# A Mamba-2 and sliding-window attention trunk on eight cores: after block 0, x and B of a group turned token-major by DMA

## The chip, the cores and the metric

One Trainium2 chip, all eight cores. Each core computes one of the eight sequences of the batch and exchanges nothing with the others. The metric is the device time of the slowest core in microseconds (us), the median of the runs shown.

## The reference, cut to what matters

Two layers over 2048 tokens of width 1024. Layer 1 is a Mamba-2 mixer and a gated FFN with a causal convolution; layer 2 is sliding-window attention and another such FFN. The change is in the mixer. Its middle, per chunk of 256 tokens in the reference (the kernel takes 128):

```python
xBC = jax.nn.silu(causal_dwconv(xBC, conv_w, conv_b))
xs, Bm, Cm = jnp.split(xBC, [SSM_INNER, SSM_INNER + SSM_GROUPS * SSM_STATE], axis=-1)
...
xd = (x * dt[..., None]).reshape(b, c, L, g, e, p)
cb = jnp.einsum("bclgn,bcsgn->bclsg", Cc, Bc)
w = cb[..., None] * decay
y_diag = jnp.einsum("bclsge,bcsgep->bclgep", w, xd)
states = jnp.einsum("bclgn,bclge,bclgep->bcgepn", Bc, decay_to_end, xd)
...
y_off = jnp.einsum("bclgn,bcgepn->bclgep", Cc, prev) * jnp.exp(a_cum)[..., None]
```

There are eight groups, each with one B and one C of 128 states and four heads of 64 channels of x. `y_diag` sums over source tokens s, `states` too: both need x, and `states` needs B, with the tokens on the partitions, the axis over which TensorE sums.

## The kernel before

**Blocks.** The 2048 tokens are four blocks (`b`) of 512. For each block run the mixer (eight groups `g`), the first FFN, the attention and the second FFN. The mixer of block b+1 runs between the FFN and attention work of the blocks before it. Activations lie feature-major in SBUF: 128 features on the partitions, 512 tokens beside each other.

**Orders written by hand.** Each of the five engines has one instruction stream, woven (`weave`) from small programs (Python generators) by the string of its name in `ORDER`: each letter lets one of them go one step further. On PE `i` is the in-projection, `s` the groups' steps, `f` the FFN, `a` the attention. The strings come from a planner with costs and due times, which are not in the kernel. An engine works strictly in its order; every wait is a semaphore reached by a named event (`x_tr`, `x_a`, ...).

**One group before the change.** The in-projection gives six chunks of 128 features (x0, x1, B, C, z0, z1). ScalarE and VectorE convolve the first four (L1143, L1547), and SiLU (L1167) leaves them in `xcb` and `BCb`, two buffers each by g % 2. Then on TensorE: `cb`, C times B in four 128x128 products (L767); `xtr`, eight 128x128 transposes of x into a PSUM bank (L774); `btr`, four of B (L781); `seg`, the decay exponents in twice two products (L791) from `SL` and `SR`, whose rows come by DMA (L2055, L2057). After each, ScalarE empties the bank: `CBb` (L1191), `xtok` (L1198), `Btok` (L1205), `Wt` with exp (L1212). VectorE multiplies `Er` (a DMA's copy of decays, L2065) into `Cs` (L1573), `xtok` by the step sizes into `xE` (L1583) and `CBb` into `Wt` (L1588). TensorE makes the four chunk `states` from `Btok` and `xE` (L804), VectorE and GpSimd carry them on (L1601, L1896), ScalarE copies them (L1227), and `ssd_out` on TensorE makes y from `Wt`, `xtok`, `Cs` and the states (L823). A group norm follows (L834, L1238, L1246, L1625).

**Banks and buffers.** The helper `solo(b, first, other)` names a bank: in block 0 each step has a bank of its own (3, 4, 5), after block 0 `cb`, `xtr`, `btr`, both `seg` and the group norm go through bank 2 (`seg` with bank 3), and the states and y through 2 and 3 too. `pe.bank(bk, event)` waits until the bank's last user is read out. In block 0 odd groups work in lent buffers in `uF`; afterwards there is one set, so that `xtok` can be overwritten only once the y of the group before is done, and `Btok` only after its states.

**Queues.** All DMAs but the casts are issued on SP's queue, in the order of its string: weight loads for two rings of five slots (`copies_in`, L2011, letters `m` and `f`), the copies of freshly cast weights out to HBM (`copies_out`, L2020, `v` and `c`), the decay rows (`d`), Er (`e`), x, positions and the results. GpSimd issues the casting loads of weights (L1882), each of which waits until the slot's last tile was read and, if it was cast, copied out.

## Time and profile before

| | |
|---|---|
| median of 3 runs | 1930.6 us (1930.58, 1930.60, 1935.92) |
| the profiled execution | 1934.42 us, span of its slowest core 1932.9 us |
| spans of the eight cores | 1915.9 to 1932.9 us |
| granted TensorE clock | 0.978 to 0.983, both dies alike |
| TensorE, VectorE, ScalarE busy | 92%, 70%, 62% |
| chain of work that ended last | PE 63%, DMA 13%, DVE 8%, issue 8%, ACT 7% |
| DMA rings, by tenths of their share | 9 or more until about 480 us, then 2 to 9 |

The span runs from the first to the last instruction of the slowest core. L774 is line 774 of the kernel; L711 is the line of all products with weights in the in-projection and the FFN, a helper's line, L911 that of the FFN's second matrix. The rings' share is the mean busy share of the 16 DMA engines; it can read slightly over 1.

### The profile page before, as it was taken

The numbers are of one execution on the slowest core, as the hardware profiler recorded it, in microseconds if no ns is written. First come the engines' busy times: TensorE is split into PE (matmuls) and PEld (weight loads), VectorE is DVE, ScalarE is ACT, GpSimd is POOL, SyncE is SP. The second block draws the span as 40 slices with busy tenths as digits, with TensorE's granted clock in tenths as the row PEclk, the third lists the DMA queues.
The fourth block names the chain that finished last, engine by engine and source line by source line (L and its number), as shares of the span: only waits on it lengthen the run. The fifth ranks groups of instructions, "written<-read, shape, count | busy, mean of one in ns | idle before, by whom it ended". The sixth has DMA issues, their size and how long they took to land.

```text
span 1932.9 us, 33188 instructions; the slowest of 8 cores (1915.9 to 1932.9 us)
## 1 busy us (share of the span) xinstructions
PE 1775.4 (92%) x9838; PEld 826.4 (43%) x10024; DVE 1354.4 (70%) x2029; ACT 1199.2 (62%) x1852; POOL 204.0 (11%) x428
## 2 busy tenths in 40 slices
PE   5687899998999999999899899899979998999999
PEld 2333444444434444444433444444434434443444
DVE  5699588997788647877677765577847765674462
ACT  4688757767767456675758566456556655674430
POOL 1222112211101210100100211101000000000000
PEclk9899999999999999999999999999989998999999
DMA  9999989989726876555855999976532632442444
GB/s 192 197 218 200 219 200 210 227 218 217 147 84 167 156 136 183 157 191 159 180 137 168 216 210 222 236 212 193 156 106 88 196 104 98 140 144 99 153 158 147
DMA packets 112077, 330.51 MB, mean 171 GB/s; under 512 B 14752, under 2 KB 33312, under 8 KB 111904
## 3 DMA queue, kind: packets, MB, share of 16 engines
q1 hardware_dynamic: 90016, 249.02, 41.6%
q0 software_dynamic: 21888, 79.37, 25.8%
q8 instruction: 86, 1.41, 0.3%
q14 instruction: 87, 0.71, 0.1%
HBM read 341.32 MB, written 66.39 MB: 211 GB/s over the span
## 4 chain that ended last, share of the span: by engine, by line
PE 63%; DMA 13%; DVE 8%; issue 8%; ACT 7%; SPq 0%; DVEq 0%; POOL 0%; ACTq 0%; POOLq 0%
PE ps_ps L711 35%; PE ps_ps L911 11%; DMA sb_ring_fw<-w 6%; PE ps_ps L867 5%; DMA w<-sb_ring_fw 4%; PE ps_ps L1044 2%; DVE sb_maccw L1547 2%; PE ps_ps L706 1%; DMA sb_ring_mw<-w 1%; PE ps_ps L823 1%; PE ps_ps L1019 1%; PE ps_ps L1001 1%; DMA as_scr<-sb_Btok 1%; PE ps_ps L967 1%; PE ps_ps L791 1%
## 5 line engine op out<-in xcount | busy, mean ns | idle before, releaser
L711 PE MATMUL ps_ps<-sb_hF,sb_ring_fw 128*128 128x512 bf16 x2406 | 549.1, 379 | 7.5 <-issue 1.6
L711 PE MATMUL ps_ps<-sb_hM,sb_ring_mw 128*128 128x512 bf16 x1484 | 354.3, 382 | 26.6 <-DVE sb_maccw L1547 7.6
L711 PEld LDWEIGHTS ps_ps<-sb_hF,sb_ring_fw 128*128 128x128 bf16 x2464 | 235.6, 98 | 287.5 <-issue 19.1
L1664 DVE SCALAR_TENSOR_TENSOR sb_faccw<-ps_ps,sb_cst,sb_faccw 128x512 f32<-128x512 f32 x352 | 260.3, 748 | 95.5 <-ACT sb_faccw L1310 80.5
L911 PE MATMUL ps_ps<-sb_ring_fw,sb_uF 128*128 128x512 bf16 x1371 | 314.9, 379 | 13.1 <-DMA sb_ring_fw<-w 10.2
L1547 DVE SCALAR_TENSOR_TENSOR sb_maccw<-ps_ps,sb_cst,sb_maccw 128x512 f32<-128x512 f32 x336 | 247.7, 747 | 43.2 <-ACT sb_maccw L1143 29.1
L711 PEld LDWEIGHTS ps_ps<-sb_hM,sb_ring_mw 128*128 128x128 bf16 x1536 | 144.2, 98 | 204.9 <-issue 52.5
L1310 ACT ACTIVATE sb_faccw<-ps_ps,sb_cst 128x512 f32<-128x512 f32 x176 | 134.8, 774 | 140.9 <-PE ps_ps L711 139.6
L911 PEld LDWEIGHTS ps_ps<-sb_ring_fw,sb_uF 128*128 128x128 bf16 x1408 | 133.5, 98 | 174.4 <-issue 24.3
L1678 DVE TENSOR_TENSOR sb_uF<-sb_uF,ps_ps 128x512 bf16<-128x512 bf16 x176 | 117.1, 681 | 39.2 <-PE ps_ps L711 31.2
L1323 ACT ACTIVATE sb_uF<-sb_faccw 128x512 bf16<-128x512 f32 x176 | 99.4, 620 | 34.1 <-DVE sb_faccw L1664 33.6
L1143 ACT ACTIVATE sb_maccw<-ps_ps,sb_cst 128x512 f32<-128x512 f32 x112 | 85.8, 773 | 53.7 <-PE ps_ps L711 53.5
L867 PE MATMUL ps_ps<-sb_ring_mw,sb_ybuf 128*128 128x512 bf16 x499 | 116.1, 384 | 3.3 <-DVE sb_ybuf L1625 1.6
L1896 POOL TENSOR_TENSOR sb_stmp<-sb_prevF,sb_cdec 128x256 f32<-128x256 f32 x112 | 75.5, 674 | 339.8 <-DVE sb_prevF L1601 327.4
L1882 POOL DMA_DIRECT2D sb_ring_fw<-w x119 | 64.9, 546 | 355.3 <-DMA w<-sb_ring_fw 141.0
L1689 DVE TENSOR_TENSOR sb_xR<-sb_xR,ps_ps 128x512 f32<-128x512 f32 x64 | 42.8, 683 | 71.5 <-PE ps_ps L911 71.5
L1227 ACT ACTIVATE sb_mid<-sb_prevF 128x256 bf16<-128x256 f32 x96 | 39.7, 414 | 79.7 <-DVE sb_prevF L1601 79.7
L1601 DVE TENSOR_TENSOR sb_prevF<-sb_stmp,ps_ps 128x256 f32<-128x256 f32 x112 | 46.7, 417 | 50.2 <-POOL sb_stmp L1896 32.5
L867 PEld LDWEIGHTS ps_ps<-sb_ring_mw,sb_ybuf 128*128 128x128 bf16 x512 | 49.9, 99 | 64.3 <-issue 8.7
L711 PE MATMUL ps_ps<-sb_hM,sb_ring_fw 128*128 128x512 bf16 x345 | 75.8, 379 | 0.4
L1212 ACT ACTIVATE sb_Wt<-ps_ps 128x1024 bf16<-128x1024 f32 x56 | 56.9, 1021 | 23.4 <-PE ps_ps L791 23.0
L1420 ACT ACTIVATE sb_maccw<-ps_ps 128x1024 bf16<-128x1024 f32 x32 | 32.6, 1018 | 39.2 <-PE ps_ps L1005 39.1
(263 smaller groups left out, 2458.7 us busy)
## 6 DMA issues: line engine op xcount, KB each, us to landing
sb_ring_fw<-w SPq DMA_DIRECT2D x165, 512.0 KB, 4.6
sb_ring_fw<-w POOLq DMA_DIRECT2D x119, 512.0 KB, 10.9
sb_ring_mw<-w SPq DMA_DIRECT2D x116, 512.0 KB, 8.5
w<-sb_ring_fw SPq DMA_DIRECT2D x76, 512.0 KB, 11.0
sb_ring_mw<-w POOLq DMA_DIRECT2D x32, 512.0 KB, 10.5
w<-sb_ring_mw SPq DMA_DIRECT2D x32, 512.0 KB, 10.4
sb_Er<-er_scr SPq DMA_DIRECT2D x28, 512.0 KB, 9.4
sb_xR<-x SPq DMA_DIRECT2D x16, 512.0 KB, 11.1
```

The source lines that it names most:

```text
L711: last = e.matmul(ps[:, bk, :], w[:, kc, :], src[:, kc, :], start=(kc == 0), stop=(kc == 7))
L867: mm = e.matmul(ps[:, bk, :], ybuf[:, k, t * 128:(t + 1) * 128], w[:, k % 4, :], start=(k == 0), stop=(k == 15))
L911: mm = e.matmul(ps[:, bk, :], uF[:, k, t * 128:(t + 1) * 128], w[:, m % 4, :], start=(k == 0), stop=(k == NFC - 1))
L1143: e.activation(acc[:, i, 3:TB + 3], ps[:, bk, :], AF.Identity, bias=C("cb", j), scale=C("cw0", j)).then_inc(*c_acc.by(b, g, i))
L1212: e.activation(Wt[:, 2 * q2:2 * q2 + 2, :], ps[:, b0:b0 + 2, :], AF.Exp).then_inc(*wt_a.by(b, g, q2))
L1310: e.activation(faccw[:, j % 4, 2:TB + 2], ps[:, bk, :], AF.Identity, bias=C(f"fcb{l}", j), scale=C(f"fcw{l}_0", j)).then_inc(*g_acc.by(b, ...
L1323: e.activation(uF[:, j, :], facc[:, j % 4, :], AF.Silu).then_inc(*g_sil.by(b, l, j))
L1547: e.scalar_tensor_tensor(v, ps[:, bk, :], C(f"cw{k}", j), v, OP.mult, OP.add).then_inc(*tap_v.by(b, g, i, k - 1))
L1664: e.scalar_tensor_tensor(v, ps[:, bk, :], C(f"fcw{l}_{k}", j), v, OP.mult, OP.add).then_inc(*gtap_v.by(b, l, j, k - 1))
L1678: e.tensor_tensor(uF[:, j, :], uF[:, j, :], ps[:, bk, :], OP.mult).then_inc(*u_v.by(b, l, j))
L1882: e.dma_start(out=ring_sb[r][:, slot, 0:n], in_=w32_d[TILE[key[1:]]][:, 0:n]).then_inc(*cast_in[r][slot].by(j))
L1896: e.tensor_tensor(buf(b, g, "stmp").rearrange("p (h d) -> p h d", d=64), prevF[:, gs].rearrange("p (h d) -> p h d", d=64), cdec[:, t, 4 * ...
```

## The change

In blocks 1 to 3 TensorE's `xtr` and `btr` and ScalarE's `xtok` and `btok` copies are gone. In their place SP gets a program `turns` (letter `k`, 48 steps): two transposing DMAs of 128 partitions x 512 from `xcb` into `xtok`, one from `BCb` into `Btok`, of 128 KB each, with the waits that the copies had. Whoever waited for `x_a` or `b_a` waits for the DMAs' semaphores, and SiLU waits for them before it overwrites `xcb` and `BCb` two groups on. Block 0 keeps its steps. All five order strings are others, in block 0 too; of these the beginning of SP's is shown.

```diff
     "SP": """
-xvvvvddvedvdvvvveddvevedxdvvvveedvvvvdexdevvvvxxvvvvvmvvmvvmmcdcccmmcemdddmccmmmdccemecdcccmdcccmdemmmccccmmedaccmmecccm
-cmmeddcccmmmmmceccttcttmmmmammmdmmddmmmmmemdddmmmeefddmemoommfffmfofffefooooffmmefffdffffffxmmxxffffoeffdmammfffdfemmfff
-mmttxttcccccmmmmamcmdmmdmmcmmmecdcccmddmcmceccccccccccccecdcccmmccdmmceccmccccocdccmmcffcfdfffffmfoemmooffmoomfffexxffff
...
+xvvvvddvdevdvvvvdedvveexddvvvvveevvxdddevvvvvexxvvvvvmvvmccdmcecvvdmcmmmddmkkmcmcmeddcckkecccmmmccmkkdcccedkkmcccmmmmekk
+acccdemkkmccecmmdckkcmmmdekcccktmtmccttmmmmammmmmmmmdkemmdmdddkkkedmdkkeemmfffkkmmffffoommmmffddeooffmkkffffeokxmfmkmoff
+fooxxeffdfffakdxmffkfefmmmmfffffkktmtttccccmmmaccccmmmmdmedmmdmmcddcckkmmmecccckkcccccccmdedccccmkccckmmcccmcccemcckckoo
...
@@ -309,6 +309,10 @@
 ATT_BEFORE = {(0, 1): 0, (1, 1): 1}
 
 GROUPS = product(range(NBLK), range(8))
+
+
+GROUPS_PE = [(b, g) for b, g in GROUPS if b == 0]
+GROUPS_DMA = [(b, g) for b, g in GROUPS if b > 0]
 
 
 def lent_set(b, g):
@@ -531,8 +535,8 @@
     cd_mm = event("cd_mm", RB)
     in_mm = event("in_mm", product(RB, R8, range(6)))
     cb_mm = event("cb_mm", GROUPS)
-    x_tr = event("x_tr", GROUPS)
-    b_tr = event("b_tr", GROUPS)
+    x_tr = event("x_tr", GROUPS_PE)
+    b_tr = event("b_tr", GROUPS_PE)
     sg_mm = event("sg_mm", product(RB, R8, R2))
     y_mm = event("y_mm", product(RB, R8, R2))
     st_mm = event("st_mm", product(RB, R8, R4))
@@ -562,8 +566,8 @@
     c_acc = event("c_acc", product(RB, R8, R4))
     sil = event("sil", product(RB, R8, range(6)))
     cb_a = event("cb_a", GROUPS)
-    x_a = event("x_a", GROUPS)
-    b_a = event("b_a", GROUPS)
+    x_a = event("x_a", GROUPS_PE)
+    b_a = event("b_a", GROUPS_PE)
     wt_a = event("wt_a", product(RB, R8, R2))
     pb_a = event("pb_a", product(RB, R8, R4))
     sq_a = event("sq_a", product(RB, R8, R2))
@@ -620,6 +624,8 @@
     xst_d = [event(f"xst{p}", [(b, t) for b in range(2, NBLK) for t in (p, p + 2)], 16) for p in R2]
     erw, alw, asw = ([event(f"{n}{p}", range(p, NBLK, 2), 16) for p in R2] for n in ("erw", "alw", "asw"))
     er_in = [event(f"er{p}", [(b, g) for b in RB for g in range(p, 8, 2)], 16) for p in R2]
+    x_in = event("xt", [(b, g) for b, g in GROUPS_DMA for _ in R2], 16)
+    b_in = event("bt", GROUPS_DMA, 16)
     row_in = [event(f"row{p}", [(b, g) for b in RB for g in range(p, 8, 2) for _ in range(6)], 16) for p in R2]
     pos_in = event("posd", RB, 16)
     bo_in = event("bod", RB, 16)
@@ -673,6 +679,18 @@
             return p_mm.of(b, 3 + 2 * rest[0])
         h, k = divmod(rest[0], 2)
         return w_mm.of(b, 3, h) if k else w_rel.of(b, h)
+
+    def x_ready(b, g):
+        return (x_a if b == 0 else x_in).of(b, g)
+
+    def b_ready(b, g):
+        return (b_a if b == 0 else b_in).of(b, g)
+
+    def x_read(b, g):
+        return (x_tr if b == 0 else x_in).of(b, g)
+
+    def b_read(b, g):
+        return (b_tr if b == 0 else b_in).of(b, g)
 
     def in_banks(b):
         return [0, 1, 2] if b == 0 else [0, 1]
@@ -767,20 +785,19 @@
                 last = e.matmul(ps[:, bk, sl], Bg[:, sl], Cg[:, sl])
             last.then_inc(*cb_mm.by(b, g))
             yield "cb", b, g
-            bk = solo(b, 4, 2)
-            pe.bank(bk, x_a.of(b, g))
-            for t in R4:
-                for c in R2:
-                    last = e.transpose(psb(bk)[:, t * 256 + c * 128:t * 256 + (c + 1) * 128],
-                                       xcb[:, g % 2, c, t * 128:(t + 1) * 128], ident)
-            last.then_inc(*x_tr.by(b, g))
-            yield "xtr", b, g
-            bk = solo(b, 5, 2)
-            pe.bank(bk, b_a.of(b, g))
-            for t in R4:
-                last = e.transpose(psb(bk)[:, t * 128:(t + 1) * 128], Bg[:, t * 128:(t + 1) * 128], ident)
-            last.then_inc(*b_tr.by(b, g))
-            yield "btr", b, g
+            if b == 0:
+                pe.bank(4, x_a.of(b, g))
+                for t in R4:
+                    for c in R2:
+                        last = e.transpose(psb(4)[:, t * 256 + c * 128:t * 256 + (c + 1) * 128],
+                                           xcb[:, g % 2, c, t * 128:(t + 1) * 128], ident)
+                last.then_inc(*x_tr.by(b, g))
+                yield "xtr", b, g
+                pe.bank(5, b_a.of(b, g))
+                for t in R4:
+                    last = e.transpose(psb(5)[:, t * 128:(t + 1) * 128], Bg[:, t * 128:(t + 1) * 128], ident)
+                last.then_inc(*b_tr.by(b, g))
+                yield "btr", b, g
             for q2 in R2:
                 b0 = solo(b, (3, 5)[q2], 2)
                 pe.wait_ge(*row_in[g % 2].of(b, g))
@@ -796,7 +813,7 @@
 
             xE, Btok = buf(b, g, "xE"), buf(b, g, "Btok")
             pe.wait_ge(*xe_v.of(b, g))
-            pe.wait_ge(*b_a.of(b, g))
+            pe.wait_ge(*b_ready(b, g))
             for t in R4:
                 bk = y_bank(b, t // 2)
                 if t % 2 == 0:
@@ -808,7 +825,7 @@
             Wt, Cs, xtok = (buf(b, g, n) for n in ("Wt", "Cs", "xtok"))
             pe.wait_ge(*wc_v.of(b, g, 1))
             pe.wait_ge(*cs_v.of(b, g, 1))
-            pe.wait_ge(*x_a.of(b, g))
+            pe.wait_ge(*x_ready(b, g))
             pe.wait_ge(*pb_a.of(b, g, 2))
             pe.wait_ge(*(pb_a.of(b - 1, g, 3) if b > 0 else zero_v.of(1)))
             for j in R2:
@@ -1158,10 +1175,10 @@
                             if n >= 2:
                                 pb, pg = GROUPS[n - 2]
                                 if i < 2:
-                                    act.wait_ge(*x_tr.of(pb, pg))
+                                    act.wait_ge(*x_read(pb, pg))
                                     act.wait_ge(*y_v.of(pb, pg, 1, 0))
                                 else:
-                                    act.wait_ge(*b_tr.of(pb, pg))
+                                    act.wait_ge(*b_read(pb, pg))
                                     act.wait_ge(*cs_v.of(pb, pg, 1))
                             dst = xcb[:, g % 2, i, :] if i < 2 else BCb[:, g % 2, i - 2, :]
                             e.activation(dst, acc[:, i, 0:TB], AF.Silu).then_inc(*sil.by(b, g, i))
@@ -1190,20 +1207,21 @@
                     act.wait_ge(*alw[b % 2].of(b))
                 e.activation(CBb, ps[:, solo(b, 3, 2), :], AF.Copy).then_inc(*cb_a.by(b, g))
                 yield "cb", b, g
-                act.wait_ge(*x_tr.of(b, g))
-                if p is not None:
-                    act.wait_ge(*y_mm.of(*p, 1))
-                if g == 0:
-                    act.wait_ge(*tok_mm.of(b))
-                e.activation(flat(xtok), psb(solo(b, 4, 2)), AF.Copy).then_inc(*x_a.by(b, g))
-                yield "xtok", b, g
-                act.wait_ge(*b_tr.of(b, g))
-                if p is not None:
-                    act.wait_ge(*st_mm.of(*p, 3))
-                if g == 0:
-                    act.wait_ge(*asw[b % 2].of(b))
-                e.activation(flat(Btok), psb(solo(b, 5, 2))[:, 0:512], AF.Copy).then_inc(*b_a.by(b, g))
-                yield "btok", b, g
+                if b == 0:
+                    act.wait_ge(*x_tr.of(b, g))
+                    if p is not None:
+                        act.wait_ge(*y_mm.of(*p, 1))
+                    if g == 0:
+                        act.wait_ge(*tok_mm.of(b))
+                    e.activation(flat(xtok), psb(4), AF.Copy).then_inc(*x_a.by(b, g))
+                    yield "xtok", b, g
+                    act.wait_ge(*b_tr.of(b, g))
+                    if p is not None:
+                        act.wait_ge(*st_mm.of(*p, 3))
+                    if g == 0:
+                        act.wait_ge(*asw[b % 2].of(b))
+                    e.activation(flat(Btok), psb(5)[:, 0:512], AF.Copy).then_inc(*b_a.by(b, g))
+                    yield "btok", b, g
                 for q2 in R2:
                     b0 = solo(b, (3, 5)[q2], 2)
                     act.wait_ge(*sg_mm.of(b, g, q2))
@@ -1574,7 +1592,7 @@
                                     OP.mult).then_inc(*cs_v.by(b, g, q2))
                     yield "cs", b, g, q2
                     if q2 == 0:
-                        dve.wait_ge(*x_a.of(b, g))
+                        dve.wait_ge(*x_ready(b, g))
                         dve.wait_ge(*tok_v.of(b))
                         if p is not None:
                             dve.wait_ge(*st_mm.of(*p, 3))
@@ -2066,6 +2084,24 @@
                             .unsqueeze(0).to_broadcast([128, 4, TB])).then_inc(*er_in[g % 2].by(b, g))
                 yield "fetch", b, g
 
+        def turns():
+            for b, g in GROUPS_DMA:
+                p = group_before(b, g)
+                Btok, xtok = buf(b, g, "Btok"), buf(b, g, "xtok")
+                sp.wait_ge(*sil.of(b, g, 1))
+                sp.wait_ge(*y_mm.of(*p, 1))
+                if g == 0:
+                    sp.wait_ge(*tok_mm.of(b))
+                for c in R2:
+                    e.dma_start(out=xtok[:, :, c * 128:(c + 1) * 128], in_=xcb[:, g % 2, c, :], transpose=True).then_inc(*x_in.by(b, g))
+                yield "xturn", b, g
+                sp.wait_ge(*sil.of(b, g, 2))
+                sp.wait_ge(*st_mm.of(*p, 3))
+                if g == 0:
+                    sp.wait_ge(*asw[b % 2].of(b))
+                e.dma_start(out=Btok, in_=BCb[:, g % 2, 0, :], transpose=True).then_inc(*b_in.by(b, g))
+                yield "bturn", b, g
+
         def att_loads():
             for b in RB:
                 if b < NBLK - 1 or True:
@@ -2089,7 +2125,7 @@
                         yield "store", b, h, t
 
         weave(ORDER["SP"], x=loads(), t=stream_x(), m=copies_in("m"), f=copies_in("f"), v=copies_out("m"), c=copies_out("f"),
-              d=decay_rows(), e=decay_fetch(), a=att_loads(), o=stores())
+              d=decay_rows(), e=decay_fetch(), a=att_loads(), o=stores(), k=turns())
         for t in R4:
             sp.wait_ge(*out_st[t].of(NBLK - 1, 1))
         for r in "mf":
```

## Rows read from the trace of the kernel before

**Rows 1.** Page, part 1: busy time of each engine over the span.
```profile
PE 1775.4 (92%) x9838; PEld 826.4 (43%) x10024; DVE 1354.4 (70%) x2029; ACT 1199.2 (62%) x1852; POOL 204.0 (11%) x428
```

**Rows 2.** Busy time by stretch: us, busy us by engine, clock, DMA share, GB/s.
```profile
core 6: us, PE busy (x) PEld busy (x) DVE busy (x) ACT busy (x) POOL busy (x), PEclk, DMA share, GB/s
0.00:255.00 255.00, 184.14 (x1174) 91.02 (x1195) 191.96 (x288) 174.88 (x285) 52.00 (x97) 0.95 0.96 208
255.00:480.00 225.00, 210.87 (x1270) 101.09 (x1292) 193.27 (x298) 159.08 (x249) 41.30 (x84) 1.00 0.91 214
540.00:925.00 385.00, 376.88 (x2101) 174.32 (x2141) 281.79 (x431) 244.47 (x372) 43.32 (x99) 1.00 0.61 157
1000.00:1395.00 395.00, 372.46 (x2077) 170.77 (x2115) 278.44 (x424) 247.53 (x373) 46.74 (x97) 1.00 0.80 197
1100.00:1250.00 150.00, 139.68 (x764) 64.81 (x777) 91.87 (x140) 83.60 (x130) 22.18 (x46) 1.00 1.02 228
```

**Rows 3.** TensorE in order of time, group 2 of block 1: start, us, line.
```profile
322.45 0.25 PE L823 MATMUL ps_ps<-sb_Cs,sb_mid 128*64 128x128 bf16 x2
...
329.78 0.61 PE L774 MATMUL ps_ps<-sb_cm,sb_xcb 128*128 128x128 bf16 x8
330.22 1.89 PE L711 MATMUL ps_ps<-sb_hM,sb_ring_mw 128*128 128x512 bf16 x7
331.95 0.39 PE L781 MATMUL ps_ps<-sb_cm,sb_BCb 128*128 128x128 bf16 x4
332.17 1.89 PE L711 MATMUL ps_ps<-sb_hF,sb_ring_fw 128*128 128x512 bf16 x8
```

**Rows 4.** The x transposes' line L774: op, count, ns min/median/max, starts.
```profile
L774 PE MATMUL ps_ps<-sb_cm,sb_xcb x256: 216/219/314, 50.0 to 1380.6; 128*128 128x128 bf16 x128
```

**Rows 5.** The x copy's line L1198: count, ns min/median/max.
```profile
L1198 ACT ACTIVATE sb_xtok<-ps_ps x28: 1002/1019/1024, 55.4 to 1381.7; 128x1024 bf16<-128x1024 bf16 x28
```

**Rows 6.** The B copy's line L1205, same columns.
```profile
L1205 ACT ACTIVATE sb_Btok<-ps_ps x28: 577/597/602, 57.8 to 1383.8; 128x512 bf16<-128x512 bf16 x28
```

**Rows 7.** TensorE's waits, 255 to 480 us: releaser, us, times, longest.
```profile
PE ps_ps L834 <- ACT sb_Wt L1212: 1.9, 1, 1.9
PE ps_ps L791 <- ACT sb_Btok L1205: 0.9, 1, 0.9
```

**Rows 8.** TensorE's waits, 1000 to 1395 us, same columns.
```profile
PE ps_ps L711 <- ACT sb_ybuf L1172: 4.3, 2, 3.1
...
PE ps_ps L774 <- ACT sb_CBb L1191: 0.6, 1, 0.6
```

**Rows 9.** VectorE, group 2 of block 1: its multiplication into xE.
```profile
337.24 1.22 DVE L1583 TENSOR_TENSOR sb_xE<-sb_xtok,sb_tokS 128x1024 bf16<-128x1024 bf16 x1
```

**Rows 10.** DMA issues, 255 to 480 us: count, KB, median us to landing.
```profile
sb_ring_fw<-w POOLq DMA_DIRECT2D x29, 512.0 KB, 13.1
w<-sb_ring_fw SPq DMA_DIRECT2D x28, 512.0 KB, 9.0
...
sb_Er<-er_scr SPq DMA_DIRECT2D x7, 512.0 KB, 9.5
sb_maccw<-x SPq DMA_DIRECT2D x2, 512.0 KB, 18.2
```

**Rows 11.** The fetch of Er, L2065: SP's ns min/median/max; landings.
```profile
L2065 SPq DMA_DIRECT2D sb_Er<-er_scr x28: 366/374/587, 46.2 to 1371.4; - x28
...
DMA to landing us min/median/max: 4.3/9.5/21.8
```

**Rows 12.** The decay rows into SL, L2057: SP's ns min/median/max.
```profile
L2057 SPq DMA_DIRECT2D sb_SL<-as_scr x64: 752/762/989, 59.5 to 1365.4; - x64
```

**Rows 13.** The x copy's line L1198 between 1100 and 1250 us: count, ns, starts.
```profile
L1198 ACT ACTIVATE sb_xtok<-ps_ps x3: 1013/1016/1023, 1102.8 to 1206.8; 128x1024 bf16<-128x1024 bf16 x3
```

**Rows 14.** The same line between 255 and 480 us.
```profile
L1198 ACT ACTIVATE sb_xtok<-ps_ps x8: 1012/1023/1024, 268.7 to 468.0; 128x1024 bf16<-128x1024 bf16 x8
```

**Rows 15.** Who waited for the B copy's line L1205, 1000 to 1395 us.
```profile
  PE ps_ps L791: 0.9, 1
```

More of the change, by code:

```diff
@@ L249 @@
+ffffssssslhllllllssslllllshsssssssssssllllllllllllllllllllllll""",
     "SP": """
[L250 to L253 removed]
@@ L255 @@
+ffffffmmfffffmmmffffmffaffffmmmmffffffffffffffffoffffofffffoffffooooffofffffffffffffffffffoooooooo""",
 }
```

92 lines of the change are left out of this document (45 added, 47 removed).

## The prediction

> **What bounds the kernel now.** I read the page's first part, then the busy time by stretch, then TensorE in order of time with what it waited for, and only then VectorE, ScalarE and the DMA rings. TensorE is busy 1775.4 of 1932.9 us and ScalarE 1199.2 [rows 1]. The stretches say where the other 157.5 us lie: 70.9 in the first 255 us, which are block 0 and are not touched in substance, 14.1 in the mixer of block 1 (255 to 480), 8.1 in that of block 2 (540 to 925), 22.5 in that of block 3 (1000 to 1395) [rows 2]. The three mixer stretches are where the change acts; the granted clock is 1.00 of 2.4 GHz in each. TensorE is 94 to 98% busy there, so what leaves its queue leaves the time, as long as its next operand is there. Two other resources are near their limit: in 255 to 480 VectorE is busy 86% and the rings 0.91; in 1100 to 1250 the rings are at 1.02, without any spare, and TensorE idles 10.3 of 150 us [rows 2].
>
> **TensorE's part.** A group has eight x transposes and four B transposes: 256 of line L774 over 32 groups are eight in each [rows 4]. In order of time the eight begin at 329.78 and the next product at 330.22, so they hold TensorE 0.44 to 0.45 us; the four begin at 331.95, the next product at 332.17: 0.22 us [rows 3]. The 219 ns of one transpose [rows 4] is its passage through the pipeline and not what it costs. 24 groups x 0.67 us = 16.1 us go, all of it on the path, since products stand back to back on both sides. The Trainium skill (VectorE: DVE Perf Modes, The three transpose paths) gives TensorE 390 ns for one 128x128 transpose; by that 288 of them would free 112 us, an estimate, where the trace's spacing of 56 ns gives 16.1 us, and the trace decides.
>
> **ScalarE's part.** 24 copies of 1.02 us and 24 of 0.60 us go [rows 5, 6], 39 us. ScalarE is not the bound; they count only where TensorE waited for them or for a bank that they held. After block 0 every step of a group but the states and the outputs goes through banks 2 and 3, so that C.B, x, B and the decay products stand in a chain there. The waits that this removes are 0.9 us behind the B copy in block 1, 0.9 behind the B copy and 0.6 in front of the x transposes in block 3 [rows 7, 8, 15]: 2.4 us. Below this, nothing; above it, the waits for ScalarE that it caused only by being late, 1.9 us for Wt and 4.3 for the SiLU of z [rows 7, 8]. I take 2.4, the waits with a removed instruction as their name, and keep 0 to 8.6.
>
> **What is added: 72 transposing DMAs on SP.** No row shows one. SP's own time for one of 128 KB is bounded below by the fetch of Er, 0.37 us for 512 pieces of 1 KB [rows 11], and above by the decay rows into SL, 0.76 us for 24 pieces of 256 B [rows 12]: were it 0.76 us for every 24 pieces of 256 B, a turn with 512 would take 16.2 us. I take 0.4 us, as the fetch has the same number of pieces over the same 128 partitions; SP then issues for 27 us more over the span, beside its waits. The upper end is a rival below.
>
> **When they land.** The x turn waits for SiLU of x and for the outputs of the group before, which read the single xtok; the B turn for SiLU of B and the states. What they feed is the product xE, then the states. In group 2 of block 1 the last output product of the group before starts at 322.45 [rows 3] and xE at 337.24 [rows 9]: 14.8 us, filled with other work of the planner's order. Eight groups run at this pace, 225/8 = 28 us each [rows 2, 14]; in blocks 2 and 3 a group has 48 to 49 us, with wider gaps. Two issues of 0.4 us and a landing like that of Er, 9.5 us in this stretch [rows 10], make 10.3 us and fit. The fetch is nearest because it too goes over SP's queue into 128 partitions. Its landings run from 4.3 to 21.8 us [rows 11], so now and then a turn comes late; I take 3 us over all groups (two of the eight late by 1.5 us), between 0 and rival C's 33.6. The Trainium skill (DMA: Bandwidth & Descriptors, Anatomy of one DMA, for the GpSimd path) has about 2.0 us fixed and bytes over 436 GB/s, 2.3 us for 128 KB, an estimate; by it no turn would be late and this term would be 0. The rows of this trace are well above it because other transfers stand ahead.
>
> **The rings.** A group's three turns carry 393 KB. At 214 GB/s with 0.91 of the rings busy [rows 2] a full ring moves 235 GB/s, so they need 1.7 us a group. In block 1 the spare is 0.09 x 225 = 20 us against 8 x 1.7 = 13.4: hidden, though barely; without that cover each us would be one. In 1100 to 1250, where nothing is spare, three groups start [rows 13]: 5.1 us if all of it reaches TensorE, 0 if none. TensorE is still 93% busy there, so I take half, 2.6. The Trainium skill (Advanced Engine Details and Errata, X-Bar Transpose) calls transposing DMAs as fast as plain ones, on which this plain rate would stand; no run here shows it yet.
>
> **What stands behind the waits on SP.** SP works in order. In the new order the turns of group 3 of block 1 stand ahead of the weight load 48 of the mixer's ring and of the copies out of FFN tiles 17 to 19; GpSimd's cast into such a slot waits for that copy, and TensorE for the cast. A slot needs 13.1 us for the cast and 9.0 for the copy [rows 10], 22.1 in all. 29 tiles in 225 us are one in 7.8, and five slots give 38.8 us, so 16.7 us remain for the products that read the tile and for SP being late. A turn that waits a few us costs nothing; its price begins when SP is held over 10 us or so. VectorE's work does not change, only its wait: if xE is late, the FFN taps and tap sums queued behind it are late too, and then the states. The SiLUs that overwrite xcb and BCb two groups on wait for the turns of a group long finished: nothing. The rest of the orders is laid out anew too, block 0 included, where TensorE idles 70.9 us; no row prices this, I take 0 and keep 5 us each way.
>
> **The sum.** -16.1 - 2.4 + 3.0 + 2.6 = -12.9 us. The profiled execution took 1934.4 us (its span of 1932.9 and 1.5 around it), so it would take 1921.5; against the median of 1930.6, 3.8 below that execution, the forecast is 1917.7.
>
> **Rivals.**
> A, more gain: ScalarE's relief also removes the waits of 1.9 and 4.3, and nothing lands late or collides. -16.1 - 8.6 = -24.7: 1905.9. For it: these waits of TensorE on ScalarE are in the trace [rows 7, 8]. Against: a late SiLU is mostly late because its table had to be loaded or its product came late, which stays. Chance 0.12.
> B, the freed time turns into waits: where VectorE and the rings set the pace (block 1, and three groups of block 3), the transposes removed, 11 x 0.67 = 7.4 us, give nothing, and the rings' 5.1 come in full: -16.1 + 7.4 - 2.4 + 3.0 + 5.1 = -3.0: 1927.6. For it: 86% and 0.91, 1.02 [rows 2]. Against: TensorE is 94% busy in block 1. Chance 0.16.
> C, slower: the x turn lands late for xE in block 1. It lands like the x loads of that stretch, 18.2 us [rows 10]: 0.8 + 18.2 - 14.8 = 4.2 late in each of eight groups, 33.6 us, and the rings' 5.1: -18.5 + 33.6 + 5.1 = +20.2: 1950.8. It decides from a landing of about 16 us on, where eight latenesses of 2.0 eat the 15.9 that is gained. Against: the order leaves 14.8 us, and Er's median is 9.5 [rows 10]. Chance 0.16.
> D, slower: a turn costs by its 256-byte pieces, on SP or in the rings. At 16.2 us each [rows 12] a group needs 48.6 us where block 1 has 28.1: 8 x 20.5 = 164 us, about 2079; blocks 2 and 3 with their 48 to 49 us just hold it. It decides when three turns need over 28 us together with SP's other work, about 7 us each. Chance 0.06. The Trainium skill (VectorE: DVE Perf Modes, The three transpose paths) has 1309 ns for one 128x128 transpose by DMA, 15.7 us for the twelve of a group, an estimate; that would overfill the rings of block 1, whose spare is 2.5 us a group by rows 2, and put 13.2 us on each of eight groups, about 2020.
> That the change does not do what it says would show as L774 with more than 64 transposes; the diff leaves no such way.
>
> **The numbers.** Forecast 0.50 with a range of its own of 1909 to 1926. Faster than 1924.8 is what 0.3%, 5.8 us, means, about what a measurement of this kernel can tell from no change; slower is over 1936.4. Faster: most of the forecast and all of A, 0.60. Same: its edge and B, 0.17. Slower: C, D and 0.01 of the forecast, 0.23. The range 1903 to 1947 leaves out D, half of C and a little below.
>
> **What the new profile would show.** L774 with 64 and L781 with 32 transposes, TensorE's busy time about 16 us less, L1198 and L1205 with 8 copies in all. A landing of the turns near 10 us and an issue near 0.4; xE waiting for a DMA no more than a few times; idle time of TensorE in 255 to 480 at most 17 us. It is wrong if the turn's landing passes 16 us, if SP is busy for several us with each, if the DMA share of block 2's stretch rises above 0.7, or if TensorE's idle time grows by what its busy time lost.

## The result and the profile after

The changed kernel takes 1958.4 us (median; 1957.7 to 1961.5) beside 1930.6 for the kernel before on the same chip, a ratio of 1.0146 with a 95% interval of 1.0129 to 1.0163: 28 us slower, where 12.9 faster was forecast. Some executions of either kernel run at a lower clock on the cores of one die or both and take longer; all ratios and medians here are of the others. In its profiled execution the eight cores span 1936.7 to 1957.0 us (before: 1915.9 to 1932.9). The rows below are those of core 6, as [rows 2], with a span of 1952.3; the slowest, core 1, ran the stretch from 320 to 480 us at a granted clock of 0.81, where core 6 has 1.00, so it is not used for stretches.

Busy time by stretch, columns as in [rows 2]:

```profile
core 6: us, PE busy (x) PEld busy (x) DVE busy (x) ACT busy (x) POOL busy (x), PEclk, DMA share, GB/s
255.00:480.00 225.00, 203.33 (x1151) 92.38 (x1148) 182.58 (x280) 138.96 (x215) 39.75 (x78) 0.98 0.94 206
540.00:925.00 385.00, 377.55 (x2051) 170.06 (x2050) 287.44 (x437) 225.71 (x350) 46.60 (x101) 1.00 0.71 167
1000.00:1395.00 395.00, 357.08 (x1889) 157.39 (x1887) 261.17 (x393) 224.32 (x341) 41.45 (x90) 0.96 0.81 191
1100.00:1250.00 150.00, 129.24 (x637) 56.71 (x636) 82.71 (x125) 74.54 (x112) 20.08 (x45) 0.95 1.02 204
```

Against [rows 2], TensorE idles 21.7 us in place of 14.1 in 255 to 480, and 20.8 in place of 10.3 in 1100 to 1250; in the second stretch the rings are as busy as before (1.02) and move 204 GB/s in place of 228. Block 2 looks unchanged on this core (7.4 in place of 8.1), but core 6 alone misleads here: 186 of its 10,024 products have no record in the trace of before, so its idle time there reads high. By the median of the eight cores TensorE's idle time went from 11.0 to 23.3 us in 255 to 480, from 6.9 to 9.6 in block 2's stretch, from 15.3 to 27.9 in 1000 to 1395 and from 7.1 to 12.7 in 1100 to 1250: about 12 us more idle time in the mixers of blocks 1 and 3 each, and 3 in that of block 2.

The two lines of the turns on core 6 (SP's ns for one, min/median/max; who waited; landings), and below them the longest pieces of the chain that ended last, on core 1:

```profile
L2096 SPq DMA_TRANSPOSE sb_xtok<-sb_xcb x48: 1201/1256/8354, 266.2 to 1402.5; - x48
...
  DVE sb_xE L1601: 22.1, 6
...
DMA to landing us min/median/max: 2.4/4.4/24.9
L2102 SPq DMA_TRANSPOSE sb_Btok<-sb_BCb x24: 1188/1536/5927, 269.0 to 1403.9; - x24
...
  PE ps_ps L821: 5.9, 3
...
DMA to landing us min/median/max: 2.4/6.7/26.3
```

```profile
251.55 9.13 DMA as_scr<-sb_Btok
284.74 19.87 DMA sb_xtok<-sb_xcb
309.44 11.20 PE ps_ps L729 x40
```

An issue takes SP 1.26 us for x and 1.54 for B (medians), three to four times the 0.37 of [rows 11]; all 72 together hold SP for 132.2 us (median of the cores). The landing's median is short (4.4 and 6.7), its tail is not (26.3), and one such landing of 19.9 us lies on the chain.

What the time is made of, over all cores: TensorE's idle time, and the time lost to the clock (each stretch times one minus its granted clock). The median core went from 1926.5 to 1946.8 us of span, 20.3 more: idle 129.1 to 156.4, lost clock 37.2 to 49.8, and a remainder of 1760.2 to 1740.6. The remainder is somewhat too small, as the clock lost in idle time stands in both of the other terms (11.1 us before, 13.9 after). With the clock counted over busy time alone, TensorE's work at full clock fell from 1768.7 to 1752.4. So the transposes did leave the queue (16.3 us), and 27.3 us of idle time and 9.8 of lower clock while busy came in.

### The profile page after: what moved, and what is told of

The parts are those of the page before. It is cut to its first block, busy times and chain, and to the rows that moved or that the text cites. A ratio compares the mean times of both kernels' runs of the same rounds, so it can differ in the third digit from the quotient of the medians.

```text
span 1957.0 us, 32871 instructions; the slowest of 8 cores (1936.7 to 1957.0 us)
## 1 busy us (share of the span) xinstructions
PE 1804.5 (92%) x9736; PEld 819.2 (42%) x9736; DVE 1355.4 (69%) x2029; ACT 1153.1 (59%) x1794; POOL 203.8 (10%) x428
## 4 chain that ended last, share of the span: by engine, by line
PE 69%; DMA 9%; ACT 7%; issue 6%; DVE 6%; SPq 2%; DVEq 0%; POOL 0%; ACTq 0%; POOLq 0%
PE ps_ps L729 39%; PE ps_ps L928 13%; PE ps_ps L884 5%; DMA sb_ring_fw<-w 4%; PE ps_ps L1061 2%; DMA w<-sb_ring_fw 1%; DMA sb_xtok<-sb_xcb 1%; DVE sb_maccw L1565 1%; PE ps_ps L840 1%; PE ps_ps L724 1%; DMA as_scr<-sb_Btok 1%; SPq L2096 1%; PE ps_ps L1018 1%; PE ps_ps L1036 1%; PE ps_ps L808 1%
## 5 line engine op out<-in xcount | busy, mean ns | idle before, releaser
L729 PE MATMUL ps_ps<-sb_hF,sb_ring_fw 128*128 128x512 bf16 x2464 | 564.0, 385 | 11.4 <-DVE sb_uF L1696 5.3
L729 PE MATMUL ps_ps<-sb_hM,sb_ring_mw 128*128 128x512 bf16 x1536 | 369.4, 391 | 19.6 <-DVE sb_maccw L1565 12.1
L928 PE MATMUL ps_ps<-sb_ring_fw,sb_uF 128*128 128x512 bf16 x1408 | 325.6, 386 | 8.7 <-DMA sb_ring_fw<-w 8.7
L1951 POOL COPY sb_faccw<-sb_edge_f 128x8 f32<-128x8 f32 (+1 forms) x48 | 11.4, 237 | 418.4 <-ACT sb_uF L1341 264.8
## 6 DMA issues: line engine op xcount, KB each, us to landing
sb_ring_mw<-w POOLq DMA_DIRECT2D x32, 512.0 KB, 10.2
```

What stands on the lines that cost most here:

```text
L729: last = e.matmul(ps[:, bk, :], w[:, kc, :], src[:, kc, :], start=(kc == 0), stop=(kc == 7))
L928: mm = e.matmul(ps[:, bk, :], uF[:, k, t * 128:(t + 1) * 128], w[:, m % 4, :], start=(k == 0), stop=(k == NFC - 1))
```

## The experiments

Ratios are to the kernel before on the same chip, with their 95% interval. "Saved or lost" is the ratio's distance from one times 1930.6 us. The last three columns are medians of the eight cores of the profiled execution; kernels with nearly the same ratio can differ there by some us, as the ratio goes by the slowest core.

```
kernel                              ratio   interval         us    span   idle  lost clock
no turns, old orders                0.9938  0.9922-0.9953  -12.0  1911.3 132.1  38.8
no turns, new orders to 700 us      0.9950  0.9932-0.9967   -9.7  1911.0 130.6  34.4
no turns, old orders to 700 us           -              -      -  1915.1 135    40.6
no turns, new orders                0.9979  0.9953-1.0005   -4.1  1924.2 138.6  43.3
plain copies, new orders            0.9993  0.9965-1.0021   -1.4  1922.9 138.1  42.9
 x copies in 128-byte pieces        1.0040  1.0019-1.0061   +7.7  1929.2 143.1  43.5
 SP held longer                     1.0048  1.0031-1.0066   +9.3  1930.3 145.8  42.4
 both                               1.0085  1.0067-1.0103  +16.4  1936.0 149.5  45.5
turns of x alone, new orders        1.0062  1.0041-1.0082  +12.0  1934.8 147.2  46.2
turns issued, nobody reads          1.0101  1.0057-1.0144  +19.5  1931.1 143.3  44.8
the change                          1.0146  1.0129-1.0163  +28.2  1946.8 156.4  49.8
turns in block 2 only, old orders   1.0016  1.0000-1.0032   +3.1  1919.9 131.8  38.9
turns in blocks 2, 3, old orders    1.0136  1.0056-1.0216  +26.3  1937.7 151.2  44.8
plain copies, old orders            1.0100  1.0060-1.0139  +19.3  1939.2 153.3  45.5
turns, old orders                   1.0354  1.0287-1.0421  +68.3  1985.8 187.2  66.7
turns on ScalarE's queue            1.0576  1.0547-1.0606 +111.2  2033.3 223.9  85.2
```

**The old orders.** The changed operations, in the orders of before: the transposes' and copies' letters struck, each k put on SP where its waits are over in the trace of before. Once with all 24 groups, once with blocks 2 and 3 only.

```diff
-GROUPS_DMA = [(b, g) for b, g in GROUPS if b > 0]
+def turned(b, g):
+    return b >= 2
...
+GROUPS_DMA = [(b, g) for b, g in GROUPS if turned(b, g)]
```

> The changed kernel's operations in the old kernel's orders: the PE and ScalarE letters of x and B after block 0 are struck out, SP's k letters stand where their waits were over in the old trace. Theory T (the turns reach xtok and Btok late where SP's queue and the rings are full, in the second and third group of block 1 and in 1100 to 1260 us): still slower than before, 1940 to 1975 us. Rival O (the newly laid orders are worse by themselves, the turns are harmless): 1912 to 1925 us.

> As the run before, but block 1 keeps its TensorE transposes; only the 16 groups of blocks 2 and 3 are turned by DMA. Theory T: block 1's loss (12 to 17 us and its low clock) is gone, 10.7 us of transposes go, block 3's full rings cost 5 to 10: 1920 to 1935 us. If the loss is spread evenly over all turns, two thirds of the changed kernel's: 1945 to 1955. Rival O: 1915 to 1925.

Measured 1.0354 and 1.0136. The first, near 1999 us, is beyond the 1975 at which its theory ended; the second, near 1957, lies just above what a loss spread over all turns would give, so the turns of blocks 2 and 3 cost too, and those of block 1 the other 42 us. So the new orders, far from being the whole loss, are what makes the turns bearable: they save 40 of 68 us. TensorE's waits in the first of these show where the old orders pay:

```profile
PE ps_ps L733 <- DVE sb_maccw L1571: 18.8, 18, 7.0
PE ps_ps L728 <- DVE sb_Cs L1497: 18.5, 4, 10.9
PE ps_ps L733 <- DMA sb_ring_mw<-w: 16.3, 4, 12.0
PE ps_ps L827 <- DVE sb_xE L1607: 14.0, 3, 10.4
```

VectorE waits for the turn in front of xE (46.2 us in seven waits on the same core), and what stands behind xE in its queue, some of the taps, is late for TensorE. The 18.5 us for Cs are no part of that: TensorE waits 17 to 19 us for Cs on the median core of every kernel here, the one before included.

**No turns at all, in either order.** The states and the products with W, and xE, read x and B as they are, feature-major, so both leave the turn out and their output is not the reference's.

```diff
-            pe.wait_ge(*b_ready(b, g))
+            if b == 0:
+                pe.wait_ge(*b_ready(b, g))
...
-              ..., o=stores(), k=turns())
+              ..., o=stores())
```

> The changed kernel's orders with no turn at all: after block 0, xE, the states and the outputs read x and B as they lie feature-major in xcb and BCb (x and B are then not transposed). Theory T and rival X: the loss is gone and the 16 us of transposes stay gone: 1905 to 1920 us. Rival O: 1940 to 1960, since the orders stay.

> The old kernel's orders with the x and B transposes and copies struck out after block 0 and nothing in their place (x and B are read feature-major, as in the run without turns: they are not transposed). In the new orders that gave no gain. If the new orders ate the 16 us (theory N): 1908 to 1918 us here. If another bound, the rings and the chain of a group, turns the freed time into waits whatever the order (rival B of the prediction): 1925 to 1935.

Measured 0.9979 in the new orders and 0.9938 in the old. Busy time by stretch, core 6 in each, first the old orders, then the new:

```profile
250.00:560.00 310.00, 292.77 (x1658) 133.12 (x1656) 263.67 (x405) 207.87 (x335) 47.94 (x98) 0.98 0.78 188
1100.00:1260.00 160.00, 153.69 (x828) 70.32 (x826) 102.87 (x154) 90.72 (x140) 20.00 (x45) 1.00 0.92 225
```

```profile
250.00:560.00 310.00, 287.13 (x1608) 131.99 (x1606) 254.29 (x390) 200.45 (x321) 48.81 (x96) 0.97 0.82 196
1100.00:1260.00 160.00, 150.62 (x810) 69.06 (x809) 100.49 (x151) 88.89 (x137) 22.85 (x50) 1.00 0.97 226
```

5.6 and 3.1 us of idle time more in the two stretches; the largest wait that is new in the first is the product L808 behind ScalarE's C.B copy, 4.4 us in four waits. What striking the transposes was worth without any turn is 12.0 us; the new orders give 8 of them back (interval 2 to 14), so that the change began with 4 us in hand.

**Where the new orders lose.** Each kernel follows one set of orders as far as its own trace had come at 700 us, and the other from there. Both leave the turns out, as above.

```diff
 ORDER = {
-    "PE": """...""",
+    "PE": """<first part of one order><the rest in the other's sequence>""",
```

> The kernel without any turn (x and B read feature-major, so the output is not the reference's) in the new orders as far as its trace had come at 700 us (into block 2), and what is left in the old orders. Whole in the new orders it had a ratio to before of 0.9979, whole in the old ones 0.9938. Theory 1, that the new orders lose in block 1, where TensorE's idle time of 250 to 560 us rose from about 17 to 23 us: about 0.997 to 0.999 (1925 to 1930 us). Theory 2, that they lose behind it, in block 3's first groups: 0.993 to 0.995 (1917 to 1921 us).

> The mirror of it: the kernel without any turn in the old orders up to 700 us, then in the new ones. Theory 1 (the loss lies in block 1): 0.993 to 0.995 (1917 to 1921 us). Theory 2 (it lies behind 700 us): 0.997 to 0.999 (1925 to 1930 us). If both halves come out at 0.994, the loss does not belong to either stretch of the orders.

New then old gave 0.9950, so what stands ahead of 700 us costs about 2 us, not told apart from nothing, and the larger part should lie behind it. The mirror has two executions, too few for an interval: 1921.3 and 1922.4 us beside 1929.3 to 1935.1 of the kernel before, a loss of 2 to 3 us too, not of 8. The whole (8 us) is known to within 6 us either way, so the two halves may add up to it or not, and the place of the loss stays open.

**Plain copies.** The same transfers over the same buffers and waits, not transposed; x and B then stand in the token-major buffers feature-major, so the output is not the reference's.

```diff
-  e.dma_start(out=xtok[...], in_=xcb[:, g % 2, c, :], transpose=True)
+  e.dma_start(out=xtok[...], in_=xcb[:, g % 2, c, :].rearrange("p (t n) -> p t n", t=4))
```

> The changed kernel with plain DMAs of the same bytes from the same source to the same place instead of transposing ones (x and B are then not transposed after block 0). Rival X (what is dear is the transposing form: 1.2 to 1.4 us of SP each and its time in the rings): 1920 to 1938 us, SP's time 0.4 us each. Theory T, where any DMA behind a full queue would be late: 1948 to 1960. Rival O: 1950 to 1960.

Measured 0.9993, 2.7 us above no turn at all and inside the interval. The two lines of the copies, core 6:

```profile
L2096 SPq DMA_DIRECT2D sb_xtok<-sb_xcb x48: 606/652/3952, 272.7 to 1369.7; - x48
...
  DVE sb_xE L1601: 12.6, 5
...
DMA to landing us min/median/max: 2.3/4.3/19.6
L2102 SPq DMA_DIRECT2D sb_Btok<-sb_BCb x24: 486/576/11436, 274.2 to 1370.5; - x24
```

The median landing of x (4.3) is that of the transposing form (4.4). The form costs 29 us that this median does not show. Two differences can be seen: SP's issue, 0.65 and 0.58 against 1.26 and 1.54 us (all 72 together 70.9 against 132.2 us, medians of the cores), and the ring time. The page's share of queue 1 times its span is 39.9% of 1937.4 = 773 us without turns, 42.1% of 1932.8 = 814 with plain copies and 44.0% of 1957.0 = 861 with transposing ones: 0.57 us of all sixteen rings for a plain copy of 128 KB, 1.22 for a turn. By the median core of each kernel (774, 813 and 855 us on queue 1) it is 0.54 and 1.13.

**Each cost put on the plain copies.** First x's copies cut into pieces of 128 bytes, which doubles their packets and leaves SP's median issue of x alone (0.67 us); then plain copies with a transfer of 4 KB behind each, which doubles SP's time (0.64 us and 0.65 behind it) and adds little to the rings, but has to land as well before the reader goes on; then both.

```diff
-  out=xtok[:, :, c * 128:(c + 1) * 128], in_=....rearrange("p (t n) -> p t n", t=4)
+  out=xtok.rearrange("p t (a n) -> p (t a) n", n=128)[:, :, c * 64:(c + 1) * 64], in_=....rearrange("p (t n) -> p t n", t=8)
```

```diff
   e.dma_start(out=xtok[...], in_=...).then_inc(*x_in.by(b, g))
+  e.dma_start(out=hold_d[b * 8 + g, c], in_=xcb[0:16, g % 2, c, 0:128]).then_inc(*x_in.by(b, g))
```

> The changed kernel with the x turns as plain copies cut into pieces of 128 bytes (1,024 packets of 128 bytes for each 128 KB, where the turning transfer has 512 of 256 bytes and more time for each), B's as plain copies of 1,024 bytes; x and B then stay feature-major, so the output is not the reference's. Theory 1, that a turn costs by the packet time it puts on the rings and by its hold of SP, whatever its form: the 48 x copies come near the turning form's 1.1 us of each ring, and the kernel lands two thirds of the way from the plain copies (1935.0) to the changed kernel (1958.4), 1943 to 1952 us, with an SP issue of about 1 us. Theory 2, that the loss belongs to the turning form itself: as the plain copies, 1933 to 1939 us.

> The kernel with plain copies (ratio to before 0.9993), and behind each of its 72 copies one more transfer of 4 KB (16 pieces of 256 bytes) into a scratch tensor that nobody reads; x and B stay feature-major, so the output is not the reference's. It adds an SP issue of about 0.4 to 0.7 us for each turn, so that SP is held about as long as by a turning transfer (1.2 to 1.4 us), and next to nothing to the rings. Theory 1, that the time for which SP is held is what a turning transfer costs: about what the turning form lost beyond the plain copies, a ratio of 1.008 to 1.015 (1946 to 1960 us). Theory 2, that the rings' time is what costs (128-byte pieces, which lengthened the ring time and not the issue, went from 0.9993 to 1.0040): 0.998 to 1.003 (1928 to 1938 us).

> The changed kernel with plain copies in which both costs are put back: x's in pieces of 128 bytes (alone 1.0040), and a transfer of 4 KB behind each (alone 1.0048), from 0.9993 without either; x and B stay feature-major, so the output is not the reference's. Theory 1, that ring time and held SP add: 0.9993 + 0.0047 + 0.0055 = 1.0095, between 1.007 and 1.012 (1944 to 1954 us). Theory 2, that they stand for the same wait and do not add: 1.003 to 1.006 (1936 to 1943 us). What the changed kernel has beyond it (1.0146) is then the turning form's own.

1.0040, 1.0048 and 1.0085 against 0.9993: 9.1, 10.6 and 17.8 us, each known to within 6 or 7. The third lies above either alone, so the two edits add. The first (near 1938 us) fell into its theory 2, the second between its theories, the third into its theory 1. But they do not part rings from SP. The small pieces raised x's own packet time from 29.6 to 41.9 us of all rings, and queue 1 as a whole not at all (813 and 814 us, medians; 855 with turns); what they raised is SP's time. These are the two lines with small pieces on core 2, whose plain copies read 605/661/3353 and 486/554/12753:

```profile
L2096 SPq DMA_DIRECT2D sb_xtok<-sb_xcb x48: 605/666/14302, 267.4 to 1385.8; - x48
L2102 SPq DMA_DIRECT2D sb_Btok<-sb_BCb x24: 543/1091/14654, 269.0 to 1386.6; - x24
```

Summed over all issues of a core, median of the cores, SP is held 70.9 us by the plain copies, 121.5 with small pieces, 118.8 with the added transfers and 168.6 with both, and the kernels' times follow: 9 to 11 us for each 50 us of SP. The turns hold it for 132.2 and cost 29 us more than plain copies, where this rate gives 11 to 13. The rest, 16 to 18 us, comes with the 42 us of ring time that neither edit put back. The SP line of the added transfer shows that its price comes as lateness of x again:

```profile
L2098 SPq DMA_DIRECT2D hold_scr<-sb_xcb x48: 607/626/9939, 272.4 to 1380.7; - x48
...
  DVE sb_xE L1602: 28.0, 5
```

**x alone.** Without B's 24 turns (B is read feature-major, so the output is not the reference's).

```diff
-                e.dma_start(out=Btok, in_=BCb[:, g % 2, 0, :], transpose=True).then_inc(*b_in.by(b, g))
```

> The changed kernel without the 24 turns of B: the state product reads B feature-major (its output is not the reference's), the 48 turns of x stay, waited for as before. Theory 1, a price per transfer: from 1932.0 without any turn to 1958.4 with 72, 48 turns give 1932.0 + 48/72 x 26.4 = 1949.6 us, between 1946 and 1953. Theory 2, that the first stages lose by x alone, which xE and the y step wait for, while B has slack: 1955 to 1959 us. Theory 3, that the third transfer of each group is what fills the queue: 1932 to 1942 us.

1.0062, near 1943 us, which is 16 of the 32 us that all 72 turns cost above none: it lies between the ranges of theory 1 (a price per transfer, 21 us) and theory 3, and the 16 are known to within 6 or 7, so a price per transfer is possible and not confirmed.

**Turns that no reader waits for.** All 72 are issued as in the change, each group's after those of the group before have landed; TensorE and VectorE read the feature-major buffers, so the output is not the reference's. Only what overwrites a buffer later still waits for them.

```diff
-            pe.wait_ge(*x_ready(b, g))
+            if b == 0:
+                pe.wait_ge(*x_ready(b, g))
...
+                if (b, g) != (1, 0):
+                    sp.wait_ge(*x_in.of(*GROUPS[GROUPS.index((b, g)) - 1]))
```

> The changed kernel with every transposing DMA issued as it is, but nobody on TensorE or VectorE waits for one or reads what it brings (x and B are read feature-major and not transposed). Theory L (the loss is the lateness of the turns, waited for by xE and the states): 1930 to 1938 us, as without turns. Rival S (the loss is SP and the rings, held by the transposing form, so that weights and decay rows come late): 1948 to 1960.

1.0101: 24 of the 32 us are there with no reader waiting, known to within 10, from three executions. By the median core, averaged over the executions, it is 12 of 19. Either way the larger part needs no reader. TensorE's waits on the slowest core show one path, the weights, 25.5 us directly for tiles of the ring:

```profile
PE ps_ps L932 <- DMA sb_ring_fw<-w: 14.2, 8, 5.0
PE ps_ps L729 <- DVE sb_uF L1709: 12.1, 4, 9.9
PE ps_ps L729 <- DMA sb_ring_fw<-w: 11.3, 2, 10.3
```

That core is the worst: on the median core TensorE waits 14.7 us for tiles of the rings, and 10.6 without turns.

**Another queue.** The turns issued by ScalarE in place of SP, at places in its order where their waits should be over.

```diff
-              d=decay_rows(), e=decay_fetch(), a=att_loads(), o=stores(), k=turns())
+        weave(ORDER["ACT"], ..., k=turns())
```

> The changed kernel with the turns issued from ScalarE's queue, at the places where their waits are over in the run without turns; SP's order is the same without its k letters. If SP's full queue makes the turns late and holds what is behind them: 1930 to 1942 us, turns land within 5 us in block 1. If the rings themselves are the limit: 1950 or more. If ScalarE's 1.2 us for each issue comes dear (87 us more of it, where it lost 39): 1940 to 1960 with TensorE waiting for ScalarE.

1.0576, the worst of all. It is also beyond all of its forecasts. The turns have a queue of their own in this trace, 4.4% of all rings over 2045.1 us, which is 1.25 us for one and agrees with the 1.22 above. ScalarE's issue takes as long (1.36 and 1.61 us), and stands in front of copies that TensorE waits for: 38.0 us for the C.B copy in eleven waits.

```profile
PE ps_ps L808 <- ACT sb_CBb L1208: 38.0, 11, 7.8
PE ps_ps L729 <- DVE sb_maccw L1583: 34.4, 20, 17.2
```

**Block 2 alone,** where the rings are at 0.61 [rows 2] and groups 48 us apart: the old orders, `turned` with b == 2, TensorE's transposes elsewhere.

> The kernel before in its own orders, with the groups of block 2 alone turned by transfers (24 of the 72), blocks 1 and 3 on TensorE as before. Theory 1, that a turn costs where rings and SP are full: block 2 has a DMA share of about 0.5, so its third of the gain (8 x 0.67 = 5.4 us) is kept: 1925 to 1930 us. Theory 2, that the turns cost SP time and lateness there too: a third of what the kernel with blocks 2 and 3 turned loses or more, 1931 to 1945 us.

1.0016 (1.0000 to 1.0032). Even there nothing is won: TensorE's idle time of 640 to 960 us rose from 10.2 to 14.4 (medians of the cores), which takes 4.2 of the 5.4 us of the eight groups. That the kernel is some 3 us slower, and not 1 faster, this does not explain; the interval leaves 0 to 6. No version was found that beats the kernel before.

**Plain copies in the old orders.** The first kernel of all with plain copies, so that x and B stay feature-major and the output is not the reference's.

> The kernel with the changed operations in the old orders (2003.9 us) with plain copies in place of the turning transfers; x and B stay feature-major, so the output is not the reference's. Theory 1, that the old orders leave no room between the step that frees the buffer and the reader, so that any transfer there is late: 1965 to 2000 us. Theory 2, that the turning form is what is late there: 1925 to 1945 us (1919.1 without any transfer and not more than 20 on it).

1.0100, where no transfer gave 0.9938 and transposing ones 1.0354. That is near 1950 us, between the two theories; both hold a part: 31 us for any transfer at those places, 49 more for the transposing form.

## How a turn reaches TensorE

Core 6 of the changed kernel, around 1100 us, has one path in one piece. SP, then the rings from 1091 to 1103, GpSimd, VectorE and TensorE (start, us, what, idle before it and who ended it):

```profile
1086.96 5.93 SPq L2102 DMA_TRANSPOSE sb_Btok<-sb_BCb  x1
1092.99 28.55 SPq L2038 DMA_DIRECT2D w<-sb_ring_fw  x5
```

```profile
DMA packets 827, 0.52 MB, mean 43 GB/s; under 512 B 743, under 2 KB 743, under 8 KB 827
...
q1 hardware_dynamic: 740, 0.20, 77.8%
q0 software_dynamic: 87, 0.32, 39.5%
...
w<-sb_ring_fw SPq DMA_DIRECT2D x2, 512.0 KB, 22.5
sb_ring_fw<-w POOLq DMA_DIRECT2D x2, 512.0 KB, 22.0
sb_Btok<-sb_BCb SPq DMA_TRANSPOSE x1, 26.3
```

```profile
1116.67 0.53 POOL L1900 DMA_DIRECT2D sb_ring_fw<-w  x1 [16.06 <-DMA w<-sb_ring_fw]
...
1119.75 0.20 POOL L1951 COPY sb_faccw<-sb_edge_f 128x8 f32<-128x8 f32 x1
```

```profile
1120.06 0.75 DVE L1682 SCALAR_TENSOR_TENSOR sb_faccw<-ps_ps,sb_cst,sb_faccw 128x512 f32<-128x512 f32 x1 [15.78 <-POOL sb_faccw L1951]
```

```profile
1121.55 8.13 PE L729 MATMUL ps_ps<-sb_hF,sb_ring_fw 128*128 128x512 bf16 x24 [9.50 <-DVE sb_uF L1696]
```

The B turn holds SP 5.9 us and takes 26.3 to land. The rings are full of the packets of the group's three turns: 694 packets of 256 bytes take 8.9 of the 12 us of all rings, 205 ns each, where the median in this kernel is 18. They move 43 GB/s, where the kernel before moved 193 in the same 12 us. The copy out of a weight slot is issued late and lands in 22.5 us. GpSimd's next cast waits 16.1 us for it, and GpSimd works in order: behind the cast stands a copy of 0.2 us that VectorE needs, which idles 15.8 us; TensorE idles 9.5. Right behind this idle time the granted clock is 0.69 from 1121 to 1131, which is another 3 us, and 1.00 after it. No instruction of this chain reads the turn.

The path is real and it is not the whole loss. VectorE's long wait behind that small copy comes at most once on a core, between 1098 and 1126 us: on three of eight cores in the changed kernel (4.5, 15.8 and 15.8 us), on five with unread turns (5.4 to 19.7), on none with plain copies or without turns.

## Why the prediction was wrong

**TensorE's part** was right: 64 and 32 transposes are left, and TensorE's work at full clock fell by 16.3 us (16.1 forecast). The Trainium skill's 390 ns per transpose (VectorE: DVE Perf Modes, The three transpose paths) gives 112, an estimate from it; the trace does not agree. The reading of the idle time around it was too high: the four stretches named hold 115.6 of the 157.5 us and not all, and core 6 reads high throughout (10.3 in 1100 to 1250 beside 7.1 on the median core).

**ScalarE's part, -2.4 us**, did not come. The copies went (those of block 0 are left, 8 of x and 8 of B, and its busy time fell by 46 us), but without turns in the old orders TensorE's idle time rose by 3.0 in place of falling by 2.4: of 16.1 + 2.4 forecast 12.0 were measured.

**The new orders, "no row prices this, I take 0"**: the first term that failed, +8 us (interval about 2 to 14), beyond the 5 kept for it, though the interval does not exclude 5. Without turns they lose; with turns they save 40. A price for the orders alone has little meaning: they trade TensorE's back-to-back work for room in front of xE.

**SP's issue, "I take 0.4 us, as the fetch has the same number of pieces"**: failed. It is 1.26 to 1.54 us, three to four times the fetch, and up to 8.4 (14.3 for a pair on core 7, behind nine transfers of 512 KB issued in the 12 us before). Plain copies are held as long now and then (up to 12.8), so that tail is not the turning form's own. Of the 29 us between plain copies and turns 11 to 13 go with SP's time, an estimate from the kernels with plain copies in which SP was held longer. The bound taken from pieces on SL's row was far too high as well; the fetch's row says nothing of a transposing issue.

**The rings, 2.6 us from the plain byte rate**: failed, and it is the step that rival D had in small. A plain copy takes the 0.57 us that the prediction worked out (1.7 a group) and costs nothing measurable; a turn takes 1.13 to 1.22. The other 16 to 18 of the 29 us come with it; that it is the ring time which costs them is argued, as no kernel here has the ring time without the turns. The Trainium skill's rule that transposing DMAs are as fast as plain ones (Advanced Engine Details and Errata, X-Bar Transpose) agrees with the median landing of x, 4.4 beside 4.3 us. With the ring time and with the whole, 1.0146 beside 0.9993, it does not.

**The landings, 3 us**: the estimate of 9.5 was above the median, yet the tail decides: xE waited 22.1 us in six waits on core 6. Being read costs 9 us (1.0146 against 1.0101), give or take 9. So rival C named the right wait and not what it is worth: it put VectorE's waits, 33.6 us, straight into the time, and its landing of 18.2 is the tail and not the rule. That its 1950.8 us lie near the 1958.4 measured is luck.

**What stands behind SP, "its price begins when SP is held over 10 us or so"**: the chain was named and its price was not. 24 us (12 by the median core) are lost with nobody reading a turn. The slot's margin of 16.7 us was worked out from median landings. These did not rise (casts 10.5 us, copies out 6.7 in block 1's stretch, beside 13.1 and 9.0), but single ones did, as 22.5 and 22.0 around 1100; and GpSimd's small copies, which stand behind its casts, were not in it.

Of the signs that the prediction named, two against it came: the DMA share of block 2's stretch passed 0.7 (0.71), and TensorE's idle time grew by more than its busy time lost; and its idle time in 255 to 480 was 21.7 us, where at most 17 was forecast. A landing over 16 us came in the tail alone, and SP is held 1.8 us by a turn on average, not several.

Summed up from the runs, with plain copies as the step between: -12.0 (the struck work) + 8 (new orders) + 2.7 (plain transfers) + 9.1 (small pieces) + 10.6 (added transfers) - 1.9 (together less than their sum) + 11.8 (what the transposing form has beyond both) = +28.3 us. The names in the second half are those of the edits; by cause the step from plain copies to turns, 29 us, reads 11 to 13 with SP's time and 16 to 18 with the turns' own ring time, the last argued from what is left.

## What to carry to other kernels

A transfer that no engine waits for still costs where its queue and the rings carry the weights: count what it holds of the issuing engine and of the rings, in the form that will be used, before counting what it frees on TensorE. Here 0.67 us of TensorE per group was traded for 4 us of SP by the medians, 5.5 with its waits behind other transfers, and 3.4 to 3.7 of all rings. When a cost is put back by an edit, sum in the trace what the edit changed: the small pieces were meant for the rings and held SP. Try the new operation alone, in plain form and unread, before orders are laid out for it.

## What the runs showed of the hardware

- A transposing DMA of 128 KB holds the issuing engine's queue for 1.2 to 1.5 us (SP) or 1.4 to 1.6 (ScalarE), a plain one of the same tile 0.5 to 0.65 (medians).
- Its packets stall. The median packet of 256 bytes takes 18 ns in either form. With plain copies at most 12 of 27,648 such packets of a core are longer than 200 ns; in the changed kernel it is 446 to 785 of 39,936, up to 6.5 us each, and they hold 22 to 33 us of all rings. The casts of 4,096-byte packets longer than 2 us go from 7 to 25 (before) to 43 to 128. These counts are from the packet records of the traces. That the stalls are what the turning form costs beyond SP's time is argued from them, not shown, and whether they come of one core's casts or of the other cores' turns was not tried.
